# Byte masks, own x scaled by its rstd once, and h added to the down sums in PSUM, in a hybrid decoder layer on eight cores

### What does this kernel compute?

```python
h = x + mixer(rms_norm(x, norm1_w))     # dilated attention and gated DeltaNet, gated and merged
y = h + conv_glu(rms_norm(h, norm2_w))  # w_up to 2 x 2816, conv of 3, silu(gate) * val, w_down
return rms_norm(y, final_norm_w)

def rms_norm(x, w): return x * rsqrt(mean(x * x) + 1e-6) * w
# attention: s = einsum(q, k) * 64 ** -0.5; s = where(valid, s, -inf)
#            p = exp(s - max(s)); o = p @ v / sum(p); three groups of heads and windows
# mixer inputs: one product of normalised x with w_in gives q, k, v of attention, q, k, v, z, beta
#               and decay of DeltaNet, and two gates
```

### What does the change do?

The attention masks become bytes (1 where masked) in a room of their own and are loaded once, earlier. The softmax scale moves from the mask operation into the exponential. GpSimd multiplies the own x by its rstd row once (a single operation over 8x136 columns), so that readers of jobs 20 to 49 only copy; the second attention head's queries are copied by ScalarE, and the gates' sigmoid reads PSUM. The load of the final norm's weight moves behind the first down load. The transposed h, formerly kept as rows and added by VectorE at the end, is put into the down sums by fp32 products with the unit matrix.

```diff
@@ -154,7 +154,7 @@
     fnw_d = dram_in("fnw", [P, D])
-    amask_d = dram_in("amask", [P, UNITS, SCW])
+    amask_d = nc.dram_tensor("amask", [P, UNITS, SCW], mybir.dt.uint8, kind="ExternalInput").ap()
     out_d = nc.dram_tensor("out", [P, D], F32, kind="ExternalOutput").ap()
...
@@ -255,8 +254,9 @@
     qpr, qcs = at("qpr", [P, NH, XO], QPA), at("qcs", [P, NH, OWN], QPA + NH * XO * 4)
-    gpr, orow = new("gpr", [P, 4, OWN]), new("orow", [P, P])
-    hp, hv = new("hp", [P, PTB, 2 * HALO * HALO]), new("hv", [32 + 2 * HALO, 2 * P])
+    orow = at("orow", [P, P], AMA)
+    amask = at("amask_s", [P, UNITS, SCW], room(UNITS * SCW), mybir.dt.uint8)
+    hp, hv = at("hp", [P, PTB, 2 * HALO * HALO], AMA + 512), at("hv", [32 + 2 * HALO, 2 * P], AMA + 1024)
     assert QPA + NH * (XO + OWN) * 4 <= ATTK
...
@@ -611,6 +611,7 @@
 
+        sp.dma_start(amask[:], amask_d).then_inc(s_mask, 16)
         blocks_out(0)
...
@@ -626,20 +627,17 @@
         sp.wait_ge(s_job, J_AQ)
-        for u in range(UNITS):
-            sp.dma_start(amask[:, u, :], amask_d[:, u, :]).then_inc(s_mask if u else s_mask0, 16)
-            if u < 2:
-                load(J_AQ + R_RAW + u)
+        load(J_AQ + R_RAW)
+        load(J_AQ + R_RAW + 1)
         for j in range(J_Q, J_P):
...
         sp.dma_start(xres[:], xo_d).then_inc(s_xres, 16)
-        for j in range(J_P, J_UP + R_RAW):
+        for j in range(J_P, NJ):
             load(j)
-        sp.wait_ge(s_h, KT)
-        sp.dma_start(fnw[:], fnw_d).then_inc(s_fnw, 16)
-        for j in range(J_UP + R_RAW, NJ):
-            load(j)
+            if j == J_DN:
+                sp.wait_ge(s_h, KT)
+                sp.dma_start(fnw[:], fnw_d).then_inc(s_fnw, 16)
         sp.wait_ge(s_fy, 2)
...
@@ -684,6 +682,9 @@
                                         bc(prm[:, PR_N1:PR_N1 + KT].unsqueeze(2), [P, KT, n]), ALU.mult).then_inc(s_xo, 1)
+        pool.wait_ge(s_xo, 4)
+        pool.wait_ge(s_rro, 2)
+        nc.gpsimd.tensor_tensor(xow_all[:], xow_all[:], bc(rro_all[:].unsqueeze(1), [P, KT, XF]), ALU.mult).then_inc(s_xo, 1)
         lows(J_K + 10)
...
@@ -862,7 +863,7 @@
             p = pb[u % 2][:, 0:SC if u else SCH]
-            nc.scalar.activation(p, p, ACT.Exp, bias=anm[:, u:u + 1], accum_out=aden[:, u:u + 1]).then_inc(s_ex, 1)
+            nc.scalar.activation(p, p, ACT.Exp, bias=anm[:, u:u + 1], scale=ATT_SCALE, accum_out=aden[:, u:u + 1]).then_inc(s_ex, 1)
 
...
@@ -882,6 +883,13 @@
 
+        act.wait_ge(s_qz, 2)
+        for j in range(J_AQ, J_Q):
+            gi, p = (j - J_AQ) // 2, (j - J_AQ) % 2
+            act.wait_ge(s_job, j + 1)
+            raw = own_room(j)[DH:P, 0:OWN]
+            nc.scalar.activation(qh[DH:P, gi, p, :, 1], raw[:, 0:HALO], ACT.Copy)
+            nc.scalar.activation(qs[DH:P, gi, p, :, QR:2 * QR], by_residue(raw[:, HALO:OWN]), ACT.Copy).then_inc(s_evq, 1)
         level_evac(0, 3)
...
@@ -934,8 +942,8 @@
         def own(j):
-            act.wait_ge(s_ev, j + 1)
-            nc.scalar.activation(gates[:, j - J_G, :], gpr[:, j % 4, :], ACT.Sigmoid).then_inc(s_silu, 1)
+            act.wait_ge(s_job, j + 1)
+            nc.scalar.activation(gates[:, j - J_G, :], own_room(j)[:, 0:OWN], ACT.Sigmoid).then_inc(s_silu, 1)
 
...
@@ -1006,13 +1014,11 @@
         highs(split_no(J_DN + 4))
-        act.wait_ge(s_htp, 1)
-        nc.scalar.activation(htok[:], B[:, 2 * BANK:4 * BANK], ACT.Copy).then_inc(s_hto, 1)
         highs(split_no(NJ - 1))
...
             c = slice(i * BANK, (i + 1) * BANK)
-            act.wait_ge(s_fo, i + 1)
-            nc.scalar.activation(fjunk[:, c], fo[:, c], ACT.Square, accum_out=fss[:, i:i + 1]).then_inc(s_fsq, 1)
+            act.wait_ge(s_job if i else s_dnh, NJ if i else R_HI)
+            nc.scalar.activation(fjunk[:, c], B[:, c], ACT.Square, accum_out=fss[:, i:i + 1]).then_inc(s_fsq, 1)
         act.wait_ge(s_frs, 1)
...
@@ -1237,19 +1243,14 @@
             v_read(j)
-        dve.wait_ge(s_rro, 2)
         for j in range(J_AQ, J_Q):
...
                 dve.wait_ge(s_qz, 2)
-            for hh in range(2):
-                r = slice(hh * DH, (hh + 1) * DH)
-                raw, row = own_room(j)[r, 0:OWN], rro[r, XO - OWN:XO]
-                nc.vector.tensor_tensor(qh[r, gi, p, :, hh], raw[:, 0:HALO], row[:, 0:HALO], ALU.mult)
-                ins = nc.vector.tensor_tensor(qs[r, gi, p, :, hh * QR:(hh + 1) * QR], by_residue(raw[:, HALO:OWN]),
-                                              by_residue(row[:, HALO:OWN]), ALU.mult)
-            ins.then_inc(s_ev, 1)
+            raw = own_room(j)[0:DH, 0:OWN]
+            nc.vector.tensor_copy(qh[0:DH, gi, p, :, 0], raw[:, 0:HALO])
+            nc.vector.tensor_copy(qs[0:DH, gi, p, :, 0:QR], by_residue(raw[:, HALO:OWN])).then_inc(s_ev, 1)
             if j < J_AQ + 2:
...
@@ -1257,18 +1258,16 @@
             if u == 0:
-                dve.wait_ge(s_mask0, 16)
-            if u == 1:
-                dve.wait_ge(s_mask, 16 * (UNITS - 1))
+                dve.wait_ge(s_mask, 16)
             if u >= 2:
...
             n = SC if u else SCH
-            nc.vector.scalar_tensor_tensor(pb[u % 2][:, 0:n], score_room(u), ATT_SCALE, amask[:, u, 0:n], ALU.mult,
+            nc.vector.scalar_tensor_tensor(pb[u % 2][:, 0:n], amask[:, u, 0:n], NEG, score_room(u), ALU.mult,
                                            ALU.add).then_inc(s_scev, 1)
...
             dve.wait_ge(s_mx, u + 1)
-            nc.vector.tensor_scalar(anm[:, u:u + 1], amx[:, u:u + 1], -1.0, None, ALU.mult).then_inc(s_nm, 1)
+            nc.vector.tensor_scalar(anm[:, u:u + 1], amx[:, u:u + 1], -ATT_SCALE, None, ALU.mult).then_inc(s_nm, 1)
 
...
@@ -1345,15 +1344,9 @@
             if j < J_Z:
-                nc.vector.tensor_tensor(qpr[:, j - J_Q, :], own_room(j)[:, 0:XO], rro[:], ALU.mult).then_inc(s_ev, 1)
-            elif j < J_G:
-                nc.vector.tensor_tensor(z[:, j - J_Z, :], own_room(j)[:, 0:OWN], rro[:, XO - OWN:XO],
-                                        ALU.mult).then_inc(s_ev, 1)
+                nc.vector.tensor_copy(qpr[:, j - J_Q, :], own_room(j)[:, 0:XO]).then_inc(s_ev, 1)
             else:
-                if j >= J_G + 4:
-                    dve.wait_ge(s_silu, S_Z + j - J_G - 3)
-                nc.vector.tensor_tensor(gpr[:, j % 4, :], own_room(j)[:, 0:OWN], rro[:, XO - OWN:XO],
-                                        ALU.mult).then_inc(s_ev, 1)
+                nc.vector.tensor_copy(z[:, j - J_Z, :], own_room(j)[:, 0:OWN]).then_inc(s_ev, 1)
 
...
@@ -1559,22 +1539,14 @@
         lows(NJ - 1)
-        dve.wait_ge(s_hto, 1)
         dve.wait_ge(s_fnw, 16)
-        for i in range(2):
-            c = slice(i * BANK, (i + 1) * BANK)
-            if i == 0:
-                dve.wait_ge(s_dnh, R_HI)
-            else:
-                dve.wait_ge(s_job, NJ)
-            nc.vector.tensor_tensor(fo[:, c], B[:, c], htok[:, c], ALU.add).then_inc(s_fo, 1)
-            dve.wait_ge(s_fo, i + 1)
-            nc.vector.tensor_tensor(htok[:, c], fo[:, c], fnw[:, c], ALU.mult).then_inc(s_fn, 1)
-            dve.wait_ge(s_fsq, i + 1)
-            if i == 0:
-                nc.vector.tensor_scalar(fms[:, 0:1], fss[:, 0:1], 1.0 / D, EPS, ALU.mult, ALU.add).then_inc(s_fms, 1)
+        dve.wait_ge(s_fsq, 1)
+        nc.vector.tensor_tensor(htok[:, 0:BANK], B[:, 0:BANK], fnw[:, 0:BANK], ALU.mult).then_inc(s_fn, 1)
+        nc.vector.tensor_scalar(fms[:, 0:1], fss[:, 0:1], 1.0 / D, EPS, ALU.mult, ALU.add).then_inc(s_fms, 1)
         dve.wait_ge(s_fms, 1)
+        dve.wait_ge(s_fsq, 2)
         nc.vector.scalar_tensor_tensor(fms[:, 1:2], fss[:, 1:2], 1.0 / D, fms[:, 0:1], ALU.mult, ALU.add).then_inc(s_fms, 1)
+        nc.vector.tensor_tensor(htok[:, BANK:D], B[:, BANK:D], fnw[:, BANK:D], ALU.mult).then_inc(s_fn, 1)
         dve.wait_ge(s_fn, 2)
...
@@ -1753,13 +1725,14 @@
             if j == J_AQ:
-                pe.wait_ge(s_xo, 4)
+                pe.wait_ge(s_xo, 5)
                 pe.wait_ge(s_ev, J_AV + 2)
...
                 pe.wait_ge(s_ev, j - 1)
+                pe.wait_ge(s_evq, j - 1 - J_AQ)
             elif j <= J_G:
...
@@ -1767,9 +1740,10 @@
             elif j < J_G + 8:
-                pe.wait_ge(s_ev, j - 1)
+                if j >= J_G + 2:
+                    pe.wait_ge(s_silu, S_Z + j - J_G - 1)
             else:
-                pe.wait_ge(s_ev, j - 3)
+                pe.wait_ge(s_silu, S_Z + j - J_G - 3)
                 if j == J_G + 8:
...
@@ -2177,15 +2154,15 @@
                 ins.then_inc(s_job, 1)
-                if j == J_UP + 1:
+                if j == J_UP + 3:
+                    pe.wait_ge(s_hms, 1)
                     for m in range(KT):
-                        ins = nc.tensor.transpose(B[:, 2 * BANK + m * P:2 * BANK + (m + 1) * P], hT[:, m, HALO:OWN], ident)
-                    ins.then_inc(s_htp, 1)
+                        mm(B[:, m * P:(m + 1) * P], hT[:, m, HALO:OWN], ident, start=m % 4 == 0, stop=False)
         def down(k, halves):
...
```

(35 more changed lines are left out.)

### What did one profiled run look like?

The page is one execution under the profiler, slowest core; times in us unless marked ns, Lnnn a source line. Parts: engine busy times, 40 slices in busy tenths (PEclk is TensorE's granted clock), DMA queues, the critical chain, the costliest instruction groups (busy, mean ns, idle before and its releaser), DMA issues.

```text
span 524.8 us, 12035 instructions; the slowest of 8 cores (517.1 to 524.8 us)
## 1 busy us (share of the span) xinstructions
PE 493.5 (94%) x4445; PEld 441.3 (84%) x4445; DVE 283.7 (54%) x603; ACT 188.6 (36%) x349; POOL 100.2 (19%) x89
## 2 busy tenths in 40 slices
PE   2999999999999999988999989999999999997894
PEld 1467777788899999977788879999999999997683
DVE  1635465686554626365577514453432655536884
ACT  3923555533434010002122136423213433326772
POOL 1131111319653112293241000000000000000000
PEclk9999999999999999998999999998999999999999
DMA  7932211162232323392120296421773999999931
GB/s 184 322 111 51 72 40 41 40 203 80 81 75 77 88 45 94 63 300 102 41 60 27 85 306 230 157 91 57 227 260 105 298 334 340 318 319 327 334 155 40
DMA packets 38758, 81.11 MB, mean 155 GB/s; under 512 B 17932, under 2 KB 19118, under 8 KB 38446
## 3 DMA queue, kind: packets, MB, share of 16 engines
q1 hardware_dynamic: 38702, 80.35, 49.1%
HBM read 79.01 MB, written 1.33 MB: 153 GB/s over the span
## 4 chain that ended last, share of the span: by engine, by line
PE 79%; DVE 6%; ACT 5%; issue 4%; DMA 4%; SPq 1%; DVEq 0%; ACTq 0%; POOLq 0%
PE A L1592 24%; PE A L1597 6%; PE A L1599 6%; PE A L1598 6%; PE B L2187 5%; PE B L1592 3%; DMA xraw<-xT 2%; PE A L1748 2%; PE A L1750 2%; PE A L1749 2%; DVE cs L1096 2%; PE A L1901 2%; ACT w_hi L761 1%; PE B L2028 1%; PE A L1812 1%
## 5 line engine op out<-in xcount | busy, mean ns | idle before, releaser
L1597 PE MATMUL A<-xh,w_hi 128*128 128x512 f32 (+2 forms) x208 | 79.2, 381 | 1.1 <-DVE xl L1043 0.8
L1599 PE MATMUL A<-xh,w_lo 128*128 128x512 f32 (+2 forms) x208 | 77.2, 371 | 0.0
L1598 PE MATMUL A<-xl,w_hi 128*128 128x512 f32 (+2 forms) x208 | 77.1, 371 | 0.0
L1592 PE MATMUL A<-hn,w_raw 128*128 128x130 f32 x640 | 72.2, 275 | 3.6 <-DVE cv L1551 3.6
L1592 PEld LDWEIGHTS A<-hn,w_raw 128*128 128x128 f32 x640 | 71.8, 190 | 4.0 <-issue 3.9
L384 POOL TENSOR_TENSOR w_lo<-w_raw,w_hi 128x1024 fp32r<-128x1024 f32 x19 | 45.5, 2397 | 121.7 <-ACT w_hi L761 121.7
L761 ACT ACTIVATE w_hi<-w_raw 128x1024 fp32r<-128x1024 f32 x41 | 42.8, 1053 | 56.4 <-PE A L1750 22.9
L1597 PEld LDWEIGHTS A<-xh,w_hi 128*128 128x128 f32 x208 | 39.3, 189 | 13.6 <-issue 7.9
L1096 DVE SCALAR_TENSOR_TENSOR cs<-pr,prm,cs 128x1024 f32<-128x1024 f32 x24 | 36.4, 1518 | 21.8 <-ACT cs L809 20.1
L1592 PE MATMUL A<-xow,w_raw 128*128 128x130 f32 x352 | 44.3, 276 | 1.8 <-DVE qs L1250 1.0
L1599 PEld LDWEIGHTS A<-xh,w_lo 128*128 128x128 f32 x208 | 39.3, 189 | 6.6
(11 more groups left out here) (292 smaller groups left out, 913.0 us busy)
## 6 DMA issues: line engine op xcount, KB each, us to landing
w_raw<-wt SPq DMA_DIRECT2D x123, 512.0 KB, 8.8
xraw<-xT SPq DMA_DIRECT2D x7, 512.0 KB, 12.4
w_raw<-wt SPq DMA_DIRECT2D x9, 384.0 KB, 3.0
N<-g_d SPq DMA_DIRECT2D x2, 1024.0 KB, 9.3
amask_s<-amask SPq DMA_DIRECT2D x5, 388.0 KB, 7.5
xres<-xo SPq DMA_DIRECT2D x1, 520.0 KB, 4.8
xraw<-xT SPq DMA_DIRECT2D x2, 256.0 KB, 4.9
Tc<-t_d SPq DMA_DIRECT2D x4, 128.0 KB, 2.2
```

What stands on the lines that cost most here:

```text
L1592: return mm(out, w_raw[raw_slot(j)][:, k * P:(k + 1) * P], x, start=first, stop=last)
L1597: mm(out, wh, high, start=first, stop=False)
L1598: mm(out, wh, low_, start=False, stop=False)
L1599: return mm(out, wl, high, start=False, stop=last)
```

### How fast was the old version?

| what | value |
|---|---|
| time, 3 runs | 526.97, 571.42, 548.54 us; median 548.54 |
| profiled execution | 526.66 us; its span 524.8 us on the slowest core |
| spans of the 8 cores | 517.1 to 524.8 us |
| PE busy | 493.5 us (94%), 4445 matmuls |
| PE weight loads | 441.3 us (84%) |
| DVE, ACT, POOL busy | 283.7, 188.6, 100.2 us |
| chain that ended last | PE 79%, DVE 6%, ACT 5%, issue 4%, DMA 4% |
| DMA | 81.11 MB, mean 155 GB/s; 318 to 340 GB/s in slices 33 to 38 of 40 |

### Faster or slower?

Run time went up by 1.0%.

The changed kernel takes 530.26 to 532.32 us where the kernel before takes 525.3 to 527.0 us: the ratio is 1.0101, 95% interval 1.0077 to 1.0126, so 1% slower. The median of all six timed runs, 552.82 us, lies above the predicted range of 524 to 538 us and holds three runs in which the cores of one die (4 to 7) had a granted clock of 0.81 to 0.91 instead of 0.98 to 0.99; 18 of the 22 runs of the first four experiments have a die with a lower clock too, so those are read on cores 0 to 3, which kept theirs.

A forecast was written before the change was run, and what follows sets the result against it. The prediction took TensorE to bound the kernel nearly everywhere and summed 526.7 + 10.1 - 3.3 - 1.6 - 0.8 = 531.1 us. As other small waits may go, it took 530.5 us, range 524 to 538.

The forecast's parts named there:

- The wait: Ahead of job 2, TensorE stands still some 10.1 us for the low half behind GpSimd's multiply; hardly any later slack absorbs it.
- The clock behind the wait: After TensorE's idle time ahead of job 2, it might come back at a lower clock; no size given.
- The sigmoid of the gates read straight from PSUM by ScalarE: In the gates, ScalarE reading their PSUM could cost a little; no size given.
- The query stage: Faster reading of the queries and lighter mask traffic give about 1 us, cancelled in the sum by the unit products.
- the unit products: Adding h by products with the unit matrix costs about 0.8 us more than the transposes did.
- The stall before the last up jobs: TensorE's 3.3 us stall, nominally for cv, goes because the queue no longer waits 15.4 us for h and down weights arrive in time.
- The waits for w_lo: Without ScalarE's copy of h ahead of a w_hi, about 1.6 of the 2.2 us of these waits go.
- The end: At the kernel's end the addition of h, 0.70 us with 0.1 of hand-over, leaves the chain: 0.8 us less.

The follow-up runs named there:

- the first four experiments: Changed kernel, multiply behind job 4's low half: 519.5 us; on top, separately: gates buffered 518.0, final norm's weight early 522.4, h as rows 521.0 (cores 0 to 3).

### Why was the prediction right on the loss and wrong on what made up the rest?

**The main cause.** The change is 1% slower because GpSimd, whose order is fixed, had to wait for the rstd row (rro, the scale of the core's own rows) before it could multiply the own x, and only then made the low half of weight job 2. TensorE stood still for 10.05 us and then ran about 5 us at a granted clock of 0.50 (1.2 GHz), 12.8 us by the end of job 2. With this one multiply moved to just before the attention queries and nothing else touched, the kernel took 519.77 us, 0.987 of the kernel before; so the rest of the change is worth about 7 us and the placement costs 12.

**The wait, foreseen at 10.1 us: right.** TensorE stood still for 10.05 us, and the multiply took 2.49 us where 2.6 was expected. That no slack would absorb it was right too: the 12 us went through to the end.

**The clock behind the wait: left out of the sum, the step that failed most plainly.** The prediction named a lower clock only as something that might happen and put it at nothing. It cost 2.5 us: with TensorE kept busy by products of no use during the wait, job 2 ended 2.5 us sooner and the clock stayed at 1.00. The kernel before showed the slow restart, at its own start, in products 0.42 us apart behind a wait of 9.44 us, where they are 0.23 us apart later. The Trainium skill, page "TensorE: Matmul & The Clock Gate", section "What's actually happening", has the throttled clock as the default state that activity releases; the trace agrees, with 0.50 behind the idle stretch and 1.00 later.

**The sigmoid of the gates read straight from PSUM by ScalarE, "could cost a little": mis-sized.** With four buffers between PSUM and the sigmoid a late ScalarE did not matter. Read directly, the PSUM stays taken while ScalarE loads a table (1.28 us) ahead of the sigmoid, and TensorE waited 2.2 us. The stage got 3.2 us longer. In the kernel with the multiply moved behind job 4's low half, buffers put back shortened it by 2.2 us. The rest, about 1 us, is a second stretch of low clock that four of eight cores met there (granted clock 0.97 over the stage, 0.99 on the others), which the prediction had no term for; its cause stays open.

**The query stage, set at 1 us gained, with 0.8 us lost to the unit products (the products with the unit matrix that add h): mis-sized.** No row stood behind either size. Between the first query job and the second unit's scores 3.1 us were gained. TensorE's waits of 1.5 us for VectorE's ordered queries are gone on every core, and those of 0.7 to 2.2 us for weights on four cores, which fits mask loads that no longer stand ahead of the weights; neither was put back alone. The stretch with the unit products got 0.5 us longer, not 0.8.

**The stall before the last up jobs, 3.3 us: right, on the slowest core.** Its nominal reason was a wait for VectorE's cv (the convolution's output); it was the weight queue, which had waited 15.4 us for h. With the multiply moved behind job 4's low half and only the final norm's weight and its wait for h put back early, the stall returned: the up jobs from the third pair on took 0 to 4.3 us longer from core to core, and the spans grew by 2.9 us. The stall differs from core to core, so the median over cores gained 2.3 us here, and the slowest core, whose wait was 3.3 us, went from 75.3 to 71.5 us in these jobs.

**The waits for w_lo (the low halves of the down weights), 1.6 us by removing ScalarE's copy of h: near in size, wrong in cause.** The waits fell from 2.2 to 0.5 us and the down products got 2.2 us shorter. With h kept as rows again, copy included, the waits stayed at 0.5 us and the products took 0.5 us more. With only the weights' late loading put back the waits were 1.9 us on two of four cores and 1.1 and 0.4 on the others, and the products took 1.1 us more in the mean. So these waits came from late weights and not from the copy.

**The end, 0.8 us for VectorE's addition of h: right** (7.0 us behind the last product with the addition, 6.2 without).

So 530.5 us against 530.3 to 532.3 is close partly by luck: about 2.5 us of clock and some 3 us among the gates were missed on one side, and over 2 us in the query stage and 0.6 in the down stage on the other. The range of 524 to 538 us does not hold the median of all six timed runs, 552.82 us; no term of the sum stood for what lengthened those.

### What carries over to other kernels?

An operation added to an engine with a fixed order costs what it waits for, not what it takes: look up when its last input is ready and who needs the next thing in that order. Put it behind the last such thing, and where the neighbour engine is not held up by it. When TensorE stands still for long, add the slow restart that the same trace shows behind other long waits. And before a buffer between PSUM and an in-order engine is taken out, look at what else that engine does in the meantime, table loads above all.

### What did the runs show of the hardware that was not expected?

GpSimd and VectorE slowed each other: the multiply (128x1088, both inputs in SBUF) took 2.49 us where VectorE was reading PSUM, and 3.52 us beside conv operations that read SBUF twice, and three of those took 7.33 us. Three of the same kind took 4.06 us with GpSimd idle (job 0's, in the kernel before) and 5.25 us (job 1's, there) where one low half ran beside the first of them. Where the multiply was out of their way but three low halves in a row on GpSimd were not, they took 7.25 us. The Trainium skill, page "SBUF — State Buffer", section "SBUF: two separate sides", has a VectorE operation with two SBUF inputs and a GpSimd operation that reads SBUF take a shared pair of ports in turns; these rows fit that, as both engines were slower side by side.

The table load ahead of the gates' sigmoid, 1.28 us, is what the Trainium skill, page "ScalarE: Activation LUTs", section "What ACT_TABLE_LOAD costs", measures for the load itself (about 1283 ns); the trace has 1283 ns, and the sigmoid starts right behind it.
